# Keys shifted per core, and the own rows read as every eighth column of x

**Profile.** How to read it: one execution, slowest core, us unless ns; L and a number is a source line. 1 busy time by engine, 2 the same in 40 slices (tenths; PEclk the granted TensorE clock), 3 DMA queues, 4 the chain that set the end, 5 groups by cost and what they waited for, 6 DMA issues and landing times.

```text
span 280.5 us, 4348 instructions; the slowest of 8 cores (277.5 to 280.5 us)
## 1 busy us (share of the span) xinstructions
PE 266.5 (95%) x1728; PEld 242.9 (87%) x1728; DVE 170.6 (61%) x254; ACT 134.5 (48%) x252; POOL 27.3 (10%) x38
## 2 busy tenths in 40 slices
PE   8999599999899999999999999999999999999990
PEld 8768499999788999998888999988889998899870
DVE  0364390199878962552596944441996918479636
ACT  2473810486548624531664614442946318454520
POOL 1440000000040050002000500002002300000300
PEclk9999959999999999999999999999999999999997
DMA  5999727040943300400065201300297205002002
GB/s 99 288 345 256 254 60 234 11 151 4 223 154 108 116 3 0 152 0 0 2 224 151 77 0 30 121 2 0 67 273 262 75 2 144 6 2 75 0 2 75
DMA packets 8947, 28.39 MB, mean 101 GB/s; under 512 B 992, under 2 KB 1888, under 8 KB 8928
## 3 DMA queue, kind: packets, MB, share of 16 engines
q1 hardware_dynamic: 8928, 28.12, 33.7%
HBM read 27.59 MB, written 0.52 MB: 100 GB/s over the span
## 4 chain that ended last, share of the span: by engine, by line
PE 78%; DMA 9%; DVE 8%; SPq 1%; ACT 1%; issue 1%; DVEq 0%; ACTq 0%
PE ps L451 30%; PE ps L391 24%; PE ps L475 7%; DMA x_raw<-in_xT 5%; PE ps L551 5%; PE ps L512 4%; PE ps L566 4%; DMA first<-in_first_key 4%; PE ps L528 4%; DVE w_lo L784 2%; DVE keep L828 1%; SPq L332 1%; DVE x_lo L777 1%; ACT x_hi L607 1%; PE ps L489 1%
## 5 line engine op out<-in xcount | busy, mean ns | idle before, releaser
L451 PE MATMUL ps<-w_hi,x_hi 128*128 128x256 f32 x256 | 74.3, 290 | 3.8 <-DVE k_lo L792 3.8
L451 PE MATMUL ps<-w_lo,x_hi 128*128 128x256 f32 x256 | 73.5, 287 | 0.0
L451 PE MATMUL ps<-w_hi,x_lo 128*128 128x256 f32 x256 | 73.5, 287 | 0.0
L451 PEld LDWEIGHTS ps<-w_hi,x_hi 128*128 128x128 f32 x256 | 50.2, 196 | 4.6 <-DVE k_lo L792 4.2
L451 PEld LDWEIGHTS ps<-w_lo,x_hi 128*128 128x128 f32 x256 | 50.3, 196 | 0.4
L451 PEld LDWEIGHTS ps<-w_hi,x_lo 128*128 128x128 f32 x256 | 50.2, 196 | 0.0
L391 PE MATMUL ps<-x_hi,w_hi 128*128 128x512 f32 x112 | 43.8, 401 | 0.3 <-ACT x_hi L607 0.3
L391 PE MATMUL ps<-x_lo,w_hi 128*128 128x512 f32 x112 | 42.6, 392 | 0.1
L391 PE MATMUL ps<-x_hi,w_lo 128*128 128x512 f32 x112 | 42.6, 390 | 0.0
L784 DVE TENSOR_TENSOR w_lo<-w_raw,w_hi 128x1024 fp32r<-128x1024 f32 x30 | 35.8, 1225 | 10.1 <-ACT w_hi L607 10.1
L607 ACT ACTIVATE w_hi<-w_raw 128x1024 fp32r<-128x1024 f32 (+2 forms) x37 | 36.3, 1015 | 7.7 <-DMA w_raw<-in_w_k 4.5
(11 more groups left out here) (96 smaller groups left out, 414.9 us busy)
## 6 DMA issues: line engine op xcount, KB each, us to landing
w_raw<-in_w_qg SPq DMA_DIRECT2D x16, 512.0 KB, 4.6
w_raw<-in_w_v SPq DMA_DIRECT2D x8, 512.0 KB, 7.4
w_raw<-in_w_out SPq DMA_DIRECT2D x8, 512.0 KB, 7.3
x_raw<-in_xT SPq DMA_DIRECT2D x7, 512.0 KB, 7.5
w_raw<-in_w_k SPq DMA_DIRECT2D x6, 512.0 KB, 5.3
x_raw<-in_xT SPq DMA_DIRECT2D x2, 256.0 KB, 6.7
x_raw<-in_xT_own SPq DMA_DIRECT2D x1, 512.0 KB, 8.9
x_raw<-in_ln_g SPq DMA_DIRECT2D x1, 512.0 KB, 7.1
```

The source lines that it names most:

```text
L451: mm = nc.tensor.matmul(ps[:, PROJ[kt // 2 % 2], at:at + V_COLS], x, w, start=(k == 0 and product == 0), stop=(k == KT - 1 and product == 2))
```

**Starting point.**

| | us |
|---|---|
| time, median of three | 282.88 |
| profiled execution: time / span of its slowest core (core 0) | 282.52 / 280.5 |
| spans of the cores 0 to 7 | 280.5, 279.9, 278.7, 277.6, 277.5, 279.8, 279.7, 279.6 |
| busy on core 0: TensorE / VectorE / ScalarE | 266.5 (95%) / 170.6 (61%) / 134.5 (48%) |
| TensorE idle ahead of the first value projection, for the low keys: core 0, 1, 3, 4, 7 | 3.75, 3.7, 2.7, 2.4, 3.5 |
| the 72 matmuls behind that wait: core 0, 1, 3, 4, 7 | 11.43, 10.22, 10.38, 10.38, 10.39 |
| TensorE's granted clock (1 is full): core 0, 27 to 36 / 36 to 47 / 47 to 60 | 0.92 / 0.75 / 1.00 |

**Computes.**

```python
def stick_breaking_attention(q, k, v):           # 16 heads of 64, SEQ = 1024
    ...
        z = jnp.einsum('bhqd,bhkd->bhqk', qb, kb).astype(jnp.float32) * scale
        past = jnp.arange(q1)[None, :] < jnp.arange(q0, q1)[:, None]
        log_1mb = jnp.where(past, jax.nn.log_sigmoid(-z), 0.0)
        rev_cs = lax.cumsum(log_1mb, axis=log_1mb.ndim - 1, reverse=True)
        log_w = jax.nn.log_sigmoid(z) + rev_cs - log_1mb
        w = jnp.where(past, jnp.exp(log_w), 0.0)
        outs.append(jnp.einsum('bhqk,bhkd->bhqd', w.astype(v.dtype), vb))
...
    proj = jnp.einsum('bsd,de->bse', x, w_in)
    q, k, v, g = jnp.split(proj, 4, axis=-1)
    ...
    y = jnp.einsum('bse,ed->bsd', o * jax.nn.silu(g), w_out)
    return layer_norm(DEEPNORM_ALPHA * x + y, ln_g, ln_b)
```

**Change tried.** Each core's `xT` now starts at its own first row (the first `core` rows are dropped, as many zero rows stand at the end), so the own rows are the columns 0, 8, 16, ... of x on every core. `project_qg` reads them there as the stationary operand, 128 columns with a step of eight f32; the block `xT_own`, its load and its split are gone. The residual's parts have tiles of their own. VectorE's wait for the constants stands at the first scan.

```diff
+OWN = slice(0, SEQ, CORES)
...
-    steps = [("first", 0, 0), ("k_read", 0, 0), ("k_read", 0, 1), ("own", 0, 0), ("split_w", 0, (QG_, 0)),
+    steps = [("first", 0, 0), ("k_read", 0, 0), ("k_read", 0, 1), ("split_w", 0, (QG_, 0)),
...
-        own_hi = sb("own_hi", [P, KT, ROWS], F32R)
-        own_lo = sb("own_lo", [P, KT, ROWS], F32R)
+        res_hi = sb("res_hi", [P, DM], F32R)
+        res_lo = sb("res_lo", [P, DM], F32R)
...
             load_w(0, V_)
-            load_x(KT)
             load_w(0, QG_)
...
-                        pe.wait_ge(x_lo_done, KT + 2)
+                        pe.wait_ge(x_lo_done, KT + 1)
...
-                        x = (own_hi, own_lo, own_hi)[product][:, k, :]
+                        x = (x_hi, x_lo, x_hi)[product][:, k, OWN]
                         w = (w_hi, w_hi, w_lo)[product][:, 2 * k * P:2 * (k + 1) * P]
...
                 dve.wait_ge(sigmoids_done, n + 1)
+                if n == 0:
+
+                    dve.wait_ge(consts_loaded, 32)
...
-            dve.wait_ge(consts_loaded, 32)
             dve.wait_ge(cleared, 2)
...
+        keys = np.zeros_like(rows)
+        keys[:SEQ - core] = rows[core:]
+
         maps.append({
             **shared,
-            "xT_own": np.ascontiguousarray(own.T.reshape(KT, P, ROWS).transpose(1, 0, 2).reshape(P, KT * ROWS)),
-            "x_own": np.ascontiguousarray(own),
-            "first_key": np.ascontiguousarray(first),
+            "xT": np.ascontiguousarray(keys.T.reshape(KT, P, SEQ)),
+            "x_own": np.ascontiguousarray(rows[core::CORES]),
         })
```

More of the change, by code:

```diff
@@ L140, with stick_breaking_rows @@
 STEPS = schedule()
-def stick_breaking_rows(nc, xT, xT_own, x_own, w_qg, w_k, w_v, w_out, ln_g, ln_b, identity, first_key, out):
+def stick_breaking_rows(nc, xT, x_own, w_qg, w_k, w_v, w_out, ln_g, ln_b, identity, first_key, out):
     with ExitStack() as ctx:
@@ L197, in stick_breaking_rows @@
         y = x_raw[:, 0, :]
-        res_hi, res_lo = (t[:, :, :].rearrange("p k q -> p (k q)") for t in (own_hi, own_lo))
         x0_loaded = [sem(f"x0_loaded{h}") for h in HALVES]
@@ L337, in load_x @@
                     sp.wait_ge(x_lo_done, n - X_BUFS + 2)
-                source = xT[n] if n < KT else xT_own
-                sp.dma_start(x_raw[:, n % X_BUFS, :], source).then_inc(x_loaded[n % X_BUFS], 16)
+                sp.dma_start(x_raw[:, n % X_BUFS, :], xT[n]).then_inc(x_loaded[n % X_BUFS], 16)
             load_piece(0, 0)
@@ L364, in _ @@
                     load_w(p // GROUP + 1, V_)
-            sp.wait_ge(x_lo_done, KT + 2)
+            sp.wait_ge(x_lo_done, KT + 1)
             sp.dma_start(ln_par[:, 0, :], ln_g.broadcast_to([P, DM])).then_inc(ln_loaded, 16)
@@ L611, in x_high @@
                 act.wait_ge(x_loaded[n % X_BUFS], 16 * (n // X_BUFS + (1 if n % X_BUFS else 0)))
-                dst = x_hi[:, n, :] if n < KT else own_hi[:, :, :].rearrange("p k q -> p (k q)")
-                copy(dst, x_raw[:, n % X_BUFS, :]).then_inc(x_hi_done, 1)
+                copy(x_hi[:, n, :], x_raw[:, n % X_BUFS, :]).then_inc(x_hi_done, 1)
             def piece_high(p, n):
@@ L740, in _ @@
                     w_high(p, *i)
-                elif step == "own":
-                    x_high(KT)
                 elif step == "split_wo":
@@ L750, in _ @@
                         copy(ident_r[:, :], ident[:, :])
-                        nc.scalar.activation(res_hi, res, ACT.Copy, scale=ALPHA).then_inc(res_hi_done, 1)
+                        nc.scalar.activation(res_hi[:, :], res, ACT.Copy, scale=ALPHA).then_inc(res_hi_done, 1)
                 elif step == "qg" and i == 1:
@@ L774, in x_low @@
                 dve.wait_ge(x_hi_done, n + 2)
-                hi, lo = (x_hi[:, n, :], x_lo[:, n, :]) if n < KT else (
-                    t[:, :, :].rearrange("p k q -> p (k q)") for t in (own_hi, own_lo))
-                nc.vector.tensor_tensor(lo, x_raw[:, n % X_BUFS, :], hi.bitcast(F32),
+                nc.vector.tensor_tensor(x_lo[:, n, :], x_raw[:, n % X_BUFS, :], x_hi[:, n, :].bitcast(F32),
                                         ALU.subtract).then_inc(x_lo_done, 1)
@@ L886, in _ @@
                         dve.wait_ge(res_hi_done, 1)
-                        nc.vector.scalar_tensor_tensor(res_lo, res, ALPHA, res_hi.bitcast(F32), ALU.mult,
+                        nc.vector.scalar_tensor_tensor(res_lo[:, :], res, ALPHA, res_hi[:, :].bitcast(F32), ALU.mult,
                                                        ALU.subtract).then_inc(res_split, 1)
@@ L890, in _ @@
                     w_low(p, *i)
-                elif step == "own":
-                    x_low(KT)
                 elif step == "k_read":
@@ L979 @@
     shared = {
-        "xT": rows.T.reshape(KT, P, SEQ),
         "w_qg": np.concatenate([q, g], axis=3).reshape(PAIRS, P, 2 * DM),
@@ L988 @@
     }
+    place = np.arange(LATE) * CORES + 1
+    late = np.concatenate([place, place])[:, None] == np.arange(HALF + 1)
+    both = np.concatenate([place - HALF, place])[:, None] == np.arange(HALF)
+    shared["first_key"] = np.concatenate([late, both], axis=1).astype(ml_dtypes.bfloat16)
     shared = {n: np.ascontiguousarray(a) for n, a in shared.items()}
@@ L991 @@
     for core in range(CORES):
-        own = rows[core::CORES]
-        place = np.arange(LATE) * CORES + core + 1
-        late = np.concatenate([place, place])[:, None] == np.arange(HALF + 1)
-        both = np.concatenate([place - HALF, place])[:, None] == np.arange(HALF)
-        first = np.concatenate([late, both], axis=1).astype(ml_dtypes.bfloat16)
+        keys = np.zeros_like(rows)
+        keys[:SEQ - core] = rows[core:]
         maps.append({
             **shared,
-            "xT_own": np.ascontiguousarray(own.T.reshape(KT, P, ROWS).transpose(1, 0, 2).reshape(P, KT * ROWS)),
-            "x_own": np.ascontiguousarray(own),
-            "first_key": np.ascontiguousarray(first),
+            "xT": np.ascontiguousarray(keys.T.reshape(KT, P, SEQ)),
+            "x_own": np.ascontiguousarray(rows[core::CORES]),
         })
     nc = bacc.Bacc("TRN2", target_bir_lowering=False, num_devices=CORES, dynamic_dma_scratch_size=4096)
-    names = ("xT", "xT_own", "x_own", "w_qg", "w_k", "w_v", "w_out", "ln_g", "ln_b", "identity", "first_key")
+    names = ("xT", "x_own", "w_qg", "w_k", "w_v", "w_out", "ln_g", "ln_b", "identity", "first_key")
     args = [nc.dram_tensor(f"in_{n}", maps[0][n].shape, mybir.dt.from_np(maps[0][n].dtype), kind="ExternalInput").ap()
```

**Effect.** New time over old: 1.0635, so slower.

The changed kernel takes 300.13 us (median of 4 runs, 299.81 to 300.71) against 282.75 before: the ratio is 1.0635, 95% interval 1.0604 to 1.0666. It is slower by 17.4 us. All cores moved together: their spans are 296.4 to 297.8 us, where they were 277.5 to 280.5. TensorE's busy time rose from 266.5 to 288.2 us on the slowest core, with the same 1728 matmuls.

What follows compares the result with a forecast made beforehand. TensorE was taken to bound the kernel. From 282.75 us before, 5.5 us gained (idle time and low clock, slowest core) less 0.3 us for strided weight loads gave a forecast of 277.7 us, range 275.5 to 283.

Steps and rivals of the forecast that it cites:

- TensorE's idle time ahead of the first value projection: Before the first value projection, VectorE's wait for constants idles TensorE 3.75 us on core 0, 2.4 to 3.7 elsewhere; it goes.
- the low clock behind it: First value projection's 72 matmuls took 11.43 us at a lowered clock where 8.64 would do; 2.8 us goes too.
- the load of the own rows and its two splits: The dropped 512 KB load and two splits lie off TensorE's path; later loads come sooner and should keep pace.
- 192 weight loads with a step of 32 bytes: Strided stationary loads in the query and gate projection; no row shows their price, 0.3 us taken off the gain.
- slack of 0.03 us: Turning matmuls 0.09 us apart with 128 moving columns, 0.12 with 256: about 0.03 us of a slower load is hidden.
- strongest way to a slower kernel: Strided load takes twice 0.09 us, standing bare: 0.06 us more for each of 192, 11.5 us, less 5.5, 289 us.
- slower by over 1%: Outcome class for the whole kernel, chance 0.16; within 1% also had 0.16, faster by over 1% had 0.68.

**Why the prediction was wrong.**

It forecast 277.7 us, faster, with a range up to 283, and the kernel took 300.13. The moved wait gave 5.5 us and the strided weight loads cost 23: 282.75 - 5.5 + 23 is about 300.

**That TensorE's idle time ahead of the first value projection would go, with the low clock behind it, worth 5.5 us on the slowest core: right.** VectorE waited for the constants ahead of the low keys that TensorE needed, and its own first use of them is a scan at 58.84 us, 24 us after they had landed at 34.88 (chain of the kernel before, core 0):

```profile
58.84 1.15 DVE keep L828
```

With that wait moved and nothing else changed the kernel took 276.56 us against 282.05, 5.5 us less. The idle time of 2.4 to 4.2 us was gone, and the 72 matmuls behind it took 8.63 us in place of 10.2 to 11.4. That the figure agrees to the tenth is luck: idle time and low clock add up to 6.5 us on core 0 and to 5.3 on the next (the prediction has up to 5.4 there), whose later end would then leave a gain of 5.9, and the prediction put 5.5. In the changed kernel itself the idle time went too, but a lower clock, 0.81 from 24 to 36 us, was there all the same and took back some 1.7 us.

**That the load of the own rows and its two splits lie off TensorE's path: right.** A kernel without the load but with contiguous stationary columns took 277.12 us, and one that keeps the load, 276.56: their intervals overlap, so its removal is worth nothing that these runs can measure.

**That 192 weight loads with a step of 32 bytes would cost 0.3 us: wrong, and this is the main cause of the outcome.** They cost 23 us. With one edit to the changed kernel, reading 128 columns side by side from the same x tiles in place of every eighth, it took 277.12 us in place of 300.13. The step that failed was the guess that the price is small and mostly hidden. It rested on four matmuls with 128 moving columns that turn the weights, read as 0.09 us apart, and so on a slack of 0.03 us to the 0.12 with 256 columns. They say nothing of a strided load: with one, the matmuls stand 0.24 us apart in place of 0.12.

The 0.09 was misread, too. Four such matmuls take 0.60 us from the first start to the last end, and one record is 0.272 us long (kernel before, core 0, by form as above):

```profile
L528 PE MATMUL ps<-ident,take x96: 270/272/302, 66.6 to 263.3; 128*128 128x128 f32 x96
```

So their starts lie (0.60 - 0.27) / 3 = 0.11 us apart, and the slack was 0.01 us. The prediction named a load of twice that spacing, standing bare, as its strongest way to a slower kernel. With 0.09 that was 0.06 us for each of 192 loads and 289 us. With 0.11 the same reckoning gives 0.10 us for each load and some 296 us, much nearer to the 0.12 and the 300.13 that were measured. The range ended at 283, short of both, and slower by over 1% had a chance of 0.16, although no row bounded the price.

The busy time of those 192 matmuls on core 5, in the windows view of that line alone, first in the changed kernel, then in the run with side by side columns (window, length, matmuls, weight loads, granted clock, DMA share, GB/s):

```profile
0.00:298.00 298.00, 47.32 (x192) 47.13 (x192) 0.98 0.33 94
```

```profile
0.00:276.00 276.00, 24.58 (x192) 24.07 (x192) 0.99 0.32 101
```

The difference is 22.7 us, and the same against the run with the wait alone (24.58 us, too). The rest of the sum is small. Both of these runs have one wait that the changed kernel no longer has, presumably because the slower query projection gives VectorE time to finish ahead of it (who waited for whom: us in total, times, longest us, in the run with side by side columns):

```profile
PE ps L526 <- DVE wt L846: 1.3, 1, 1.3
```

Against it the changed kernel ran at a lower clock from 20 to 36 us: 37 key matmuls took 9.72 us and the 72 value matmuls 9.00, where the run with the wait alone had 8.39 and 8.63, together 1.7 us more. So 22.7 - 1.3 + 1.7 = 23.1, where the spans of the changed kernel and the run with the wait alone, 297.8 and 274.4 us, lie 23.4 apart. In the profile of the run with side by side columns TensorE waited 2.0 us longer for x ahead of 20 us, so its query projection started only 0.6 us sooner than the changed kernel's; 22.7 - 1.3 + 0.6 = 22.0, and its span, 275.4, is 22.4 shorter.

**What the price hangs on.** With a step of two f32 the kernel took 277.27 us and the load 195 ns (192 contiguous); with a step of four it took 296.62 us and the load 329 ns; with eight, 338 ns. So the step of 8 bytes cost no time that these runs can measure, and nearly all of the price is there at 16. The Trainium skill, page "SBUF — State Buffer", section "Door 1: The DMA port swizzle", says that SBUF has lines of 16 bytes and that at least two hits on a line are needed to absorb the access latency. The traces agree: two f32 columns to a line, 0.12 us; one to a line, 0.23 to 0.24. The same section gives 4 f32 as how far one can stride for free; taken as a step of four, that is not what was measured here (296.62 us), and the measurement decides. That the line is the mechanism is not shown beyond this, since steps of three or with another start weren't tried. Nor is it settled whether the slower load stands bare as a whole or only in part: the moving side was 256 columns in every run.

**What to carry to other kernels.**

A stationary operand gathered by a step saves a load that may be off the path, and at a step of 16 or 32 bytes it was paid here at every matmul that read it. Before doing so, look at how many bytes lie between two neighbouring columns and at how many matmuls will load them. Here the split 512 KB block of own rows cost TensorE nothing that could be measured, and the step cost it 23 us. When one change holds several independent edits, ask for the worth of each: the moved wait alone is worth 5.5 us and can be taken without the rest. And where a price has no row in the profile, a range should reach as far as the likeliest mechanism carries it.

**What the runs showed of the hardware that was not expected.**

A weight load of 128 f32 columns was recorded at 192, 195, 329 and 338 ns with steps of 4, 8, 16 and 32 bytes, and matmuls with 256 moving columns followed each other at 0.120, 0.120, 0.233 and about 0.24 us.

The changed kernel was granted a clock of 0.81, between the two levels, from 24 to 36 us in its profiled run, with no long idle time ahead of it (TensorE was busy for 11.31 of the 12 us from 8 to 20) and before its first strided load at 42.4 us. It was so on all eight cores, 0.81 to 0.85; the clock over the whole span was 0.977 to 0.988 on all cores in every run. The kernel with a step of four had 0.992 to 0.996, and 1.00 in that stretch, as had those with steps of one and two. Up to the first query projection these three run the same instructions as the changed kernel, so the program up to there does not explain it. Windows of the changed kernel, core 5:

```profile
20.00:27.00 7.00, 7.00 (x29) 5.82 (x28) 4.56 (x4) 3.71 (x4) 0.00 (x0) 0.82 1.02 272
27.00:36.00 9.00, 9.00 (x46) 7.90 (x45) 7.44 (x8) 6.33 (x8) 0.00 (x0) 0.81 0.57 184
```

It is worth some 1.7 us here. What lowered it stays open; the changed kernel was not run again beside the experiments.
